# Spreading the final norm's row during the expert search instead of after the slot table

### What does this kernel compute?

```python
def _moe(h, ...):
    p_group = jax.nn.softmax(hf @ w_rg + b_rg)             # 4 groups
    g_star = jnp.argmax(p_group, axis=-1)
    e_sel = ...                                            # the 8 expert logits of that group
    top_v, top_i = lax.top_k(e_sel, 2)
    ...                                                    # 32 gated-MLP experts, 256 wide
y_prompt = _rmsnorm(yp, norm_final)                        # 512 tokens
y_sample = _rmsnorm(ys, norm_final)                        # 32 tokens
```

### What does the change do?

The two spreading matmuls move from behind the slot table to a place among the keep-clock matmuls that stand ahead of the wait for the expert search. There they wait for the row of ones and for the load of the gains. The keep-clock calls become 6 and 4 pairs around them (13 before), and 6 instead of 5 behind the slot table. VectorE writes the row of ones ahead of the search, with a semaphore of its own, and ScalarE copies the result out before the two exponentials of the router instead of after them. The load of the gains stays where it is, behind the stores of the normed rows on GpSimd's queue.

```diff
@@ TensorE
-            keep_clock(13)
+            keep_clock(6)
+            pe.wait_ge(ones_made, 1)
+            pe.wait_ge(nfin_in, 16)
+            for c in range(2):
+                ins = mm(P[2 + c][:], ONEROW[:], NFIN[0:1, 512 * c:512 * c + 512], start=True, stop=True)
+            ins.then_inc(nfin_mm, 1)
+            keep_clock(4)
             pe.wait_ge(sel_ready, 1)
...
             pe.wait_ge(lg_out, NB)
-            pe.wait_ge(nfin_in, 16)
-            for c in range(2):
-                ins = mm(P[2 + c][:], ONEROW[:], NFIN[0:1, 512 * c:512 * c + 512], start=True, stop=True)
-            ins.then_inc(nfin_mm, 1)
-            keep_clock(5)
+            keep_clock(6)
             pe.wait_ge(gathered[0], 16)
             turn_rows(0)
@@ ScalarE
             run_units(range(NU))
+            act.wait_ge(nfin_mm, 1)
+            A(NFIN[:, 0:512], P[2][:], ACT.Copy)
+            A(NFIN[:, 512:D], P[3][:], ACT.Copy).then_inc(nfin_out, 1)
             act.wait_ge(exp_in, 2)
             A(RG[2][:], RG[2][:], ACT.Exp).then_inc(exp_out, 1)
             act.wait_ge(exp_in, 3)
             A(R1["e2"][:], R1["d"][:], ACT.Exp).then_inc(exp_out, 1)
             A(DUMMY[:], EPSC[:], ACT.Silu)
-            act.wait_ge(nfin_mm, 1)
-            A(NFIN[:, 0:512], P[2][:], ACT.Copy)
-            A(NFIN[:, 512:D], P[3][:], ACT.Copy).then_inc(nfin_out, 1)
@@ VectorE
+            V.memset(ONEROW[:], 1.0).then_inc(ones_made, 1)
             dve.wait_ge(lg_out, NB)
...
             for k in range(2):
                 row_onehot(OHR, R2["fixed"], slice(NB * k, NB * k + NB)).then_inc(slots_hot, 1)
-            V.memset(ONEROW[:], 1.0)
             link(V.memset(IF1[:], float(NOTOK)))
```

More of the change, by code:

```diff
@@ L481, in decoder_step @@
         pool_passed = sem("pool_passed")
-        nfin_in, nfin_mm, nfin_out = sem("nfin_in"), sem("nfin_mm"), sem("nfin_out")
+        nfin_in, ones_made, nfin_mm, nfin_out = (sem(n) for n in ("nfin_in", "ones_made", "nfin_mm", "nfin_out"))
         out_rows, x3_ready = sem("out_rows"), sem("x3_ready")
```

### What does the profiler show before the change?

How to read it: one execution, slowest core, us unless ns; L and a number is a source line. 1 busy time by engine, 2 the same in 40 slices (tenths; PEclk the granted TensorE clock), 3 DMA queues, 4 the chain that set the end, 5 groups by cost and what they waited for, 6 DMA issues and landing times.

```text
span 796.7 us, 12378 instructions
## 1 busy us (share of the span) xinstructions
PE 715.7 (90%) x5118; PEld 534.2 (67%) x5118; DVE 340.8 (43%) x630; ACT 246.0 (31%) x496; POOL 82.2 (10%) x135
## 2 busy tenths in 40 slices
PE   4999999999999999999999999989999977777730
PEld 3888997778999999778999977864444422222210
DVE  6653359654565336435344532751323211111128
ACT  6233474544454342334222232411111100100013
POOL 2404000000000100000000010221113121111100
PEclk9999999999999999999999999989999999999985
DMA  8732111113132722613223289889999999999945
GB/s 314 230 107 62 54 53 53 54 53 106 54 98 62 264 82 99 220 53 97 62 80 110 78 297 398 302 284 374 419 415 418 418 418 417 419 419 419 412 163 219
DMA packets 82503, 172.49 MB, mean 216 GB/s; under 512 B 8064, under 2 KB 42208, under 8 KB 82432
## 3 DMA queue, kind: packets, MB, share of 16 engines
q1 hardware_dynamic: 72736, 148.51, 50.2%
q0 software_dynamic: 9712, 23.20, 7.9%
HBM read 162.73 MB, written 18.74 MB: 228 GB/s over the span
## 4 chain that ended last, share of the span: by engine, by line
PE 69%; SPq 14%; DVE 8%; DMA 4%; ACT 3%; issue 2%; POOLq 0%; ACTq 0%; DVEq 0%
PE bank L756 44%; SPq L566 10%; PE bank L1219 7%; PE bank L1235 4%; SPq L572 3%; DMA expert_down<-in_w_exp_down 2%; DVE w_split L1593 2%; PE bank L1151 1%; ACT w_split L1273 1%; PE bank L776 1%; PE bank L1186 1%; PE bank L1041 1%; PE bank L1047 1%; DMA x_rows<-in_x_prompt 1%; DVE token_out L2185 1%
## 5 line engine op out<-in xcount | busy, mean ns | idle before, releaser
L756 PE MATMUL bank<-hT_split,w_split 128*128 128x272 f32 x1152 | 154.1, 292 | 0.0
L756 PEld LDWEIGHTS bank<-hT_split,w_split 128*128 128x128 f32 x1152 | 147.4, 188 | 2.1 <-issue 0.9
L1219 PE MATMUL bank<-expert_gate_up,gatheredT 128*64 128x512 f32 x512 | 115.0, 595 | 21.3 <-DMA expert_gate_up<-in_w_exp_up 20.4
L756 PE MATMUL bank<-w_split,hT_split 128*128 128x512 f32 (+1 forms) x576 | 130.9, 381 | 0.4 <-DVE w_split L1593 0.4
L756 PEld LDWEIGHTS bank<-w_split,hT_split 128*128 128x128 f32 x576 | 100.6, 189 | 23.1 <-issue 3.3
L1593 DVE TENSOR_TENSOR w_split<-w_raw,w_split 128x2048 fp32r<-128x2048 f32 (+1 forms) x35 | 75.9, 2168 | 83.7 <-ACT w_split L1273 83.7
L1219 PEld LDWEIGHTS bank<-expert_gate_up,gatheredT 128*64 128x64 f32 x512 | 39.4, 137 | 93.7 <-issue 62.8
L1273 ACT ACTIVATE w_split<-w_raw 128x2048 fp32r<-128x2048 f32 (+1 forms) x35 | 63.4, 1812 | 42.4 <-PE bank L756 17.5
L1235 PE MATMUL bank<-expert_down,expert_actT 128*64 128x512 f32 x256 | 58.5, 597 | 13.2 <-DMA expert_down<-in_w_exp_down 8.1
L2156 DVE TENSOR_TENSOR expert_act<-expert_silu,bank 128x256 f32<-128x256 f32 x16 | 6.7, 421 | 119.5 <-ACT expert_silu L1547 119.5
L756 PE MATMUL bank<-gla_outT_split,w_split 128*128 128x272 f32 x384 | 49.4, 288 | 0.0
(11 more groups left out here) (372 smaller groups left out, 837.0 us busy)
## 6 DMA issues: line engine op xcount, KB each, us to landing
expert_gate_up<-in_w_exp_gate SPq DMA_DIRECT2D x64, 512.0 KB, 14.4
expert_gate_up<-in_w_exp_up SPq DMA_DIRECT2D x64, 512.0 KB, 15.3
expert_down<-in_w_exp_down SPq DMA_DIRECT2D x32, 1024.0 KB, 17.2
w_raw<-in_w_in SPq DMA_DIRECT2D x15, 1024.0 KB, 5.5
w_raw<-in_w_in SPq DMA_DIRECT2D x16, 512.0 KB, 4.7
s_state<-in_state_gla POOLq DMA_DIRECT2D x4, 1024.0 KB, 9.5
out_sample_gla_state<-s_state POOLq DMA_DIRECT2D x4, 1024.0 KB, 6.1
w_raw<-in_w_proj_gla SPq DMA_DIRECT2D x8, 512.0 KB, 4.4
```

Of the source, the lines that this page charges most:

```text
L756: ins = mm(out, stat(x, k), mov(y, k), start=first and n == 0 and m == 0, stop=last and n == len(ks) - 1 and m == 2)
L1219: ins = mm(P[2 + u][64 * half:64 * half + 64, :].rearrange("p (m n) -> p m n", m=2), XT[0][:, k, 64 * half:64 * half + 64], WGU[gb][:, k / ...
```

### How long did it take before?

| what | before |
|---|---|
| median of 3 runs | 798.0 us (797.69 to 798.62) |
| the profiled execution's own time | 798.78 us |
| its span in the trace | 796.7 us |
| TensorE (PE) busy | 715.7 us, 90% of the span |
| VectorE (DVE), ScalarE (ACT), GpSimd (POOL) busy | 340.8, 246.0, 82.2 us |
| last input of the rank matmuls written by VectorE | starts at 521.06 us, takes 0.33 us |
| first gather issued by GpSimd | 527.23 us |
| gathers of the first two pairs, issue to landing | 5.6 us median |
| first transposes of gathered rows in the chain of waits | 534.91 us |

### What was expected?

The weight stream, near 417 GB/s from about 550 us, was taken to bound the kernel, its refills waiting for the first expert. Transposes 4 to 8 us later plus up to 3 us of low clock were summed to +8.5 us: 806.5 us, range 801 to 812.

### What happened to the run time?

The edit cost 1.3% of the run time.

The kernel with the change took 808.24 us (median of 4 runs, 807.47 to 809.64) against 798.31 us before it: 9.9 us slower. The ratio on record is 1.013, 95% interval 1.0112 to 1.0149. Ratios here come from runs of both kernels on the same chip and differ a little from the quotient of the two medians, which is 1.0124. The profiled execution took 807.61 us, its span is 805.6 us.

The account below looks back on a forecast made before the run.

Parts of the forecast that it names:

- the wait for the load of the gains: Ahead of the ranks: the load, issued at 516.5, lands 9.4 us later at 525.9; TensorE idles about 7 us.
- The sum up to the ranks: After 525.9: spread and four pairs, 3.5 + 3.3 us or 1.7 + 1.8 us; ranks start at 529.5 to 533, not 521.7.
- The lower clock after the pause: After the load wait: halved clock expected, spread and four pairs taking 3.5 + 3.3 us, against 1.7 + 1.8 us at full.
- What was given back: From ranks to first transposes: gather numbers at 534 to 537.5 us, quieter landing of 3 to 5 us; transposes 4 to 8 us later.
- The slow start of the first expert: At the first expert: if the clock is low when it begins, up to 3 us more go there.
- almost one for one: From first expert to end: refills wait for TensorE's first expert, so a delay before it moves the end almost equally.
- The strongest way to the other side: At the moved spread: row usable before 518.7, nothing waits, experts start 2 us earlier, giving 796 us; faster overall had 0.07.

### Why was the prediction right?

The forecast was slower, 806.5 us in a range of 801 to 812; 808.24 us was measured, against 798.31 us before. The mechanism was right. That the point came within 1.7 us is in part luck, since two terms behind it were off in opposite directions, as told below.

**The cause, the wait for the load of the gains: shown.** The forecast said that the moved matmuls, which spread the row of gains over the partitions, would wait for a 4 KB load that lands only 9.4 us after its issue, near 526 us, and that the change does not move. In the trace of the kernel after the change the load takes 9.06 us and TensorE stands idle 7.0 us. With the gains loaded early into a place of their own, and nearly everything else as in the change, the kernel took 798.19 us, a ratio of 1.0005 (0.9991 to 1.0019) to the kernel before, against 1.013 for the change. So the place, the one-row matmuls and the moved ScalarE and VectorE instructions cost nothing measurable (at most 0.2%); the wait, with what it brings about, costs the rest. One reserve: loaded that way the spread took 1.06 us, where it takes 1.91 us at the full clock in the change's own form, so up to 0.9 us of the place's own cost could be hidden there.

**The sum up to the ranks: right at its slow end.** The rank matmuls were forecast to start at 529.5 to 533 us instead of 521.7; they started at 532.16. The 10.45 us of delay are 3.3 us until the load was there (525.02 against 521.71), 3.75 us of spread and 3.39 us of keep-clock pairs (matmuls whose result nobody reads). The spread and the pairs had been put at 3.5 + 3.3 us at the halved clock.

**The lower clock after the pause: shown.** With 21 instead of 6 keep-clock pairs ahead of the wait, which kept TensorE busy until the load landed, the granted clock stayed at 1.00, spread and pairs took 3.8 us instead of 7.1, and the ratio was 1.0081 (1.0059 to 1.0103). The Trainium skill, "TensorE: Matmul & The Clock Gate", section "Loop structure matters more than you think", says that a loop with a long wait for a DMA between its matmuls drops TensorE to the lower clock. By that rule this place would run at 1.2 GHz after the wait, and the trace agrees (a granted clock of 0.52 from 525 to 532 us, after 7.0 us of pause).

**The wait is more than half of it even alone.** The kernel before, with only the wait added ahead of the ranks, took 805.06 us, ratio 1.0082 (1.0055 to 1.011). Without the four pairs between spread and ranks, the change took 805.23 us, ratio 1.0088 (1.0064 to 1.0112). These shares overlap, since each contains some of the lower clock, and are not to be added up.

**What was given back: right in kind.** Behind the slot table the spread and five pairs (3.46 + 4.04 us) made room for six pairs (4.47 us), 3.0 us less. That turns 10.45 us at the ranks into 7.4 us at the first transposes (542.31 against 534.91); the forecast was 4 to 8. (Its own terms, gather numbers at 534 to 537.5 us plus 4 to 6 us, against 534.9, give 3.1 to 8.6 us.)

**The slow start of the first expert: did not happen.** Up to 3 us more were allowed for a low clock in the first expert pair. Its gate and up matmuls took 7.09 us as before. In the chain of waits the transposes follow the six pairs without a pause, which is the likely reason: in a kernel that did have a pause there, they took 10.04 us, and with more pairs in that pause 7.09 us again. Without this term the middle of 4 to 8 us is 6, so the sum of +8.5 us leaned on some 2.5 us that never came.

**From the first transposes to the end: not one for one.** The forecast took a delay ahead of the first expert to move the end "almost one for one". The first refill of the weight buffers came 7.4 us later (547.77 against 540.36), the last weights landed 8.9 us later (770.18 against 761.30). The first refill, which waits for TensorE, was not the only thing that the stream hung on. SyncE's waits (line, what ended it, us in total, times, longest) in the kernel before, and then in the kernel after:

```profile
SPq L597 <- DMA gathered<-h_scratch,gather_rows: 17.0, 1, 17.0
```

```profile
SPq L597 <- DMA gathered<-h_scratch,gather_rows: 27.5, 1, 27.5
```

The down weights of the third buffer wait there for both gathers. They were issued 10.1 us later (544.18 against 534.03), because the gathers hang on the ranks and get nothing back behind the slot table. The landing of the last weights moved by 8.9 us, between the two. The other two forms of the change with the late load show the same, more strongly: with 21 pairs ahead of the wait the transposes moved by 2.8 us, the first refill by 3.1, these down weights by 5.8 and the last weights by 5.0; without the four pairs the figures are 3.8, 4.1, 6.7 and 6.0 us. With the wait alone they are 5.1, 5.5, 4.5 and 5.6 us. So the delay of the second gather counts beside that of the first expert. No run varied that wait by itself, and the reading is argued from these positions. In the sum this term was missing; the slow start that did not come made up for most of it: the profiled executions' spans differ by 8.9 us (805.6 against 796.7) and the medians by 9.9, where 8.5 had been added up.

**The strongest way to the other side** was that the load is in fact there before 518.7 us and the experts start 2 us earlier, giving 796 us. With the load truly early, at 280 us, the transposes started 3.3 us earlier but the time stayed at 798.19 us. TensorE, with 3 us less work behind the slot table, waited 2.0 us for the gather, and the clock fell in the first expert pair (10.04 us instead of 7.09). With ten pairs instead of six the dip was gone and the ratio still 0.9998 (0.9989 to 1.0007). So the 796 us of that other side were wrong too: no gain could be measured from taking the spread off the path behind the slot table, and one of more than 0.11%, 0.9 us, lies outside the interval.

**Open.** Why 4 KB take 9 us was not tried. In the trace the load is issued just behind a store of rows on the same queue, which itself takes up to 9.2 us, and among some 4 MB of weights issued from 511 to 516 us that keep the DMA engines 1.00 busy from 518 to 525 us. The Trainium skill, "DMA: Bandwidth & Descriptors", section "Anatomy of one DMA — SWDGE (gpsimd) path", fits 2.0 us plus the bytes over the bandwidth, an estimate of 2.0 us for this load; the traces here show 8.4 to 9.4 us under load, and the measurement decides. Where the same 4 KB were loaded at 280 us instead, as two loads of 2 KB on the same queue with the DMA engines 0.01 busy from 279 to 282 us, they landed after 1.7 and 1.8 us. So the bytes by themselves don't take 9 us; how much comes from the store ahead of them and how much from the weights was not separated.

### What carries over to other kernels?

Idle time of an engine is a place for work only if the inputs of that work are there by then: look up the landing of the load, not its issue and not its size, before a wait on it is moved ahead of a critical step. Work that is placed behind such a wait, keep-clock matmuls among it, ran here at the lower clock (spread and four pairs took 7.1 us instead of 3.8) and was added nearly in full. So put it where it delays nothing, or issue the load early into a place of its own. And when work is taken away just ahead of another wait, look at what that wait becomes: here 2.0 us of new idle time were followed by a lower clock that cost 3 us.

### What did the runs show of the hardware?

- A 4 KB load on GpSimd's queue took 8.4 to 9.4 us from issue to landing in five kernels, behind a store of rows and with the DMA engines 0.86 to 1.06 busy in every stretch from 516 to 524 us. The same bytes as two loads at 280 us, with the engines 0.01 busy from 279 to 282 us, took 1.7 and 1.8 us.
- Two fp32 matmuls that spread one row took 3.75 us at the granted clock of 0.50 and 1.91 us at 1.00. With their rows on partitions 0 and 32 instead of one partition they took 1.06 us at 1.00.
- After a pause of 3.7 us TensorE came back at a clock of 0.50 (the kernel before with the wait added, 524 to 530 us). In the kernel with the gains loaded early, a wait of 2.0 us for a gather, 1.17 us of transposes and another wait of 0.9 us were followed by 0.50 as well (534 to 539 us).
- The thin stretch around the slot table (TensorE busy for 1.88 of the 3 us from 524 to 527) did not always cost the clock: it was followed by 0.57 in the kernel before (527 to 530 us), and by 1.00 in the same stretch with the gains loaded early. What tells them apart was not found.
